# Last expert pair combined on chip, other rows read back during it, output stored from ScalarE, gate and up weights loaded in two halves

## The edit

Pair 15 of the first round isn't scattered. Its 128 rows are multiplied by a one-hot matrix `place` (128 slots by 512 tokens, made on VectorE) into six PSUM banks, the first two used twice, and VectorE adds the banks to `x_sb`. `y_scratch` is read back once pair 14 has been scattered, and is filled with zeros by one 4 MB transfer early in the kernel, as rows of pair 15 are no longer written. ScalarE issues the four output stores. The gate and up weights come in two halves of four row blocks each, with semaphores of their own, so a load moves 4 KB per partition where it moved 8 KB; a half's slot is free after its 16 matmuls. Later rounds, which this input doesn't need, combine every pair on chip.

```diff
+        zeros = ra[:, 0:2, :].rearrange("p f s -> p (f s)")
...
+        def on_chip(r, p):
+            return not isinstance(r, int) or p == PAIRS - 1
+        def mixes(r, p):
+            return 0 if isinstance(r, int) else r * PAIRS + p + 1 - PAIRS
+        def mix_banks(r):
+            return (pa[0], pt[0], pt[1], tab_bank, pa[1], h_bank) if isinstance(r, int) else (pa[0], pa[1])
...
-            def load_gate_up(e):
-                for m, v in enumerate((wg_v, wu_v)):
-                    sync.dma_start(slots[e % SLOTS][:, m * w:(m + 1) * w], v[e]).then_inc(gate_up_in[e // 2 % RING], 16)
+            def load_gate_up(e, halves=(0, 1)):
+                for h in halves:
+                    for m, v in enumerate((wg_v, wu_v)):
+                        o = h * w // 2
+                        sync.dma_start(slots[e % SLOTS][:, m * w + o:m * w + o + w // 2],
+                                       v[e][:, o:o + w // 2]).then_inc(gate_up_in[e // 2 % RING][h], 16)
...
+                if c == RING:
+                    sync.wait_ge(zero_ready, 1)
+                    sync.dma_start(y_dram.rearrange("(n p) d -> p n d", p=P),
+                                   zeros.unsqueeze(1).to_broadcast([P, 2 * TB, D])).then_inc(y_zeroed, 16)
...
+                    sync.wait_ge(res_added, TB)
                     sync.wait_ge(y_done, r * PAIRS)
                 for p in range(RING if isinstance(r, int) else 0, PAIRS):
-                    if p >= RING:
-                        sync.wait_ge(gu_done, r * PAIRS + p - RING + 1)
-                    load_gate_up(2 * p)
-                    load_gate_up(2 * p + 1)
+                    for h, freed in enumerate((gu_half, gu_done)):
+                        if p >= RING:
+                            sync.wait_ge(freed, r * PAIRS + p - RING + 1)
+                        load_gate_up(2 * p, (h,))
+                        load_gate_up(2 * p + 1, (h,))
                     if p >= RING:
                         sync.wait_ge(y_done, r * PAIRS + p - RING + 1)
                     load_down(2 * p)
                     load_down(2 * p + 1)
-            all_rounds(sync, weights)
-
-
-            sync.wait_ge(all_scattered, 1)
             y_v = y_dram.rearrange("(c t p) d -> c t p d", c=2, p=P)
-            for b in tb:
-                for c in range(2):
-                    sync.dma_start(res[:, b, c, :], y_v[c, b]).then_inc(res_in[b][c], 16)
-            o_v = out[0].rearrange("(t p) d -> t p d", p=P)
-            for b in tb:
-                sync.wait_ge(res_added, b + 1)
-                sync.dma_start(o_v[b], x_sb[:, b, :]).then_inc(out_stored, 16)
-            sync.wait_ge(out_stored, 16 * TB)
+            def round_(r):
+                weights(r)
+                if isinstance(r, int):
+                    sync.wait_ge(scattered, 16 * (PAIRS - 1))
+                    for b in tb:
+                        for c in range(2):
+                            sync.dma_start(res[:, b, c, :], y_v[c, b]).then_inc(res_in[b][c], 16)
+            all_rounds(sync, round_)
...
+                pool.memset(zeros, 0.0).then_inc(zero_ready, 1)
...
-                    scatter(r, p)
+                    if not on_chip(r, p):
+                        scatter(r, p)
             all_rounds(pool, round_)
-            rounds = pool.value_load(nr_i[0:1, 0:1], min_val=0, max_val=ROUNDS)
-            pool.wait_ge(scattered, rounds * (16 * PAIRS))
-            pool.tensor_tensor(carrier[0:1, 2:3], half_neg[0:1, 0:1], half_neg[0:1, 0:1], ALU.mult).then_inc(all_scattered, 1)
+            pool.wait_ge(out_stored, 16 * TB)
+            pool.tensor_tensor(carrier[0:1, 2:3], half_neg[0:1, 0:1], half_neg[0:1, 0:1], ALU.mult).then_inc(out_seen, 1)
...
+                if (g, f) == ('ga', 0):
+                    act_e.wait_ge(y_zeroed, 16)
...
+                if isinstance(r, int) and on_chip(r, p):
+                    act_e.activation(y_sb[:, 512:1024], po[1][:, :], ACT.Copy).then_inc(y_copied1, 1)
...
+            o_v = out[0].rearrange("(t p) d -> t p d", p=P)
+            rounds = act_e.value_load(nr_i[0:1, 0:1], min_val=0, max_val=ROUNDS)
+            for b in tb:
+                act_e.wait_ge(mix_added, rounds * (2 * TB * PAIRS) + 2 * b)
+                act_e.dma_start(o_v[b], x_sb[:, b, :]).then_inc(out_stored, 16)
...
-                pe.wait_ge(gate_up_in[p % RING], arrived(r, p, RING, 64))
+                if not isinstance(r, int):
+                    pe.wait_ge(mix_added, mixes(r, p) * (2 * TB) + MIX_BASE)
                 for k in range(KT):
+                    if k % (KT // 2) == 0:
+                        pe.wait_ge(gate_up_in[p % RING][2 * k // KT], arrived(r, p, RING, 64))
                     for s in range(2):
                         half = slice(s * CAP, (s + 1) * CAP)
                         last = pe.matmul(pa[u][half, :].rearrange("p (w f) -> p w f", w=2), x_t[:, u, k, half],
                                          expert_gu(2 * p + s)[:, :, k, :], start=(k == 0), stop=(k == KT - 1))
+                    if k == KT // 2 - 1:
+                        last.then_inc(gu_half, 1)
                 last.then_inc(gu_done, 1)
...
+            def mix(r, p):
+                n, m = r * PAIRS + p, mixes(r, p)
+                pe.wait_ge(y_copied0, n + 1)
+                pe.wait_ge(y_copied1, n + 1)
+                pe.wait_ge(place_ready, m + 1)
+                banks = mix_banks(r)
+                pe.wait_ge(idx_ready, n + 1)
+                for b in tb:
+                    for h in range(2):
+                        i = 2 * b + h
+                        if i >= len(banks):
+                            pe.wait_ge(mix_added, MIX_BASE + m * (2 * TB) + i + 1 - len(banks))
+                        pe.matmul(banks[i % len(banks)][:, :], place[:, b * P:(b + 1) * P], y_sb[:, h * 512:(h + 1) * 512],
+                                  start=True, stop=True).then_inc(mixed, 1)
...
+                    if on_chip(r, p):
+                        dve.tensor_scalar(slot_tok[half, j:j + 1], tab_bank[half, 3 * s:3 * s + 1], BIG, None, ALU.add)
...
+            def slot_places(r, p):
+                n, m = r * PAIRS + p, mixes(r, p)
+                dve.wait_ge(idx_ready, n + 1)
+                if not isinstance(r, int):
+                    dve.wait_ge(mixed, m * (2 * TB))
+                for b in tb:
+                    ins = dve.tensor_scalar(place[:, b * P:(b + 1) * P], cmask[:, :], slot_tok[:, p % LISTS:p % LISTS + 1], -float(b * P),
+                                            ALU.subtract, ALU.is_equal)
+                ins.then_inc(place_ready, 1)
+            def add_scattered(blocks):
+                for b in blocks:
+                    for c in range(2):
+                        dve.wait_ge(res_in[b][c], 16)
+                        ins = dve.tensor_tensor(x_sb[:, b, :], x_sb[:, b, :], res[:, b, c, :], ALU.add)
+                        if c == 0:
+                            link(ins)
+                    ins.then_inc(res_added, 1)
+            def add_mixed(r, p, blocks):
+                m, banks = mixes(r, p), mix_banks(r)
+                for b in blocks:
+                    if isinstance(r, int):
+                        dve.wait_ge(res_added, b + 1)
+                    elif b == 0:
+                        dve.wait_ge(mix_added, MIX_BASE + m * (2 * TB))
+                    for h in range(2):
+                        i, o = 2 * b + h, slice(h * 512, (h + 1) * 512)
+                        dve.wait_ge(mixed, m * (2 * TB) + i + 1)
+                        dve.tensor_tensor(x_sb[:, b, o], banks[i % len(banks)][:, :], x_sb[:, b, o], ALU.add).then_inc(mix_added, 1)
...
+                    if on_chip(r, p):
+                        slot_places(r, p)
                     gated_h(r, p)
                     if p + 1 < PAIRS:
                         x_features(r, p + 1)
                     if p + 3 < PAIRS:
                         indices(r, p + 3)
-                    y_half(r, p)
+                    if not on_chip(r, p):
+                        y_half(r, p)
+                    elif isinstance(r, int):
+                        add_scattered(tb[0:3])
+                        add_mixed(r, p, tb[0:2])
+                        add_scattered(tb[3:])
+                        add_mixed(r, p, tb[2:])
+                    else:
+                        y_half(r, p)
+                        add_mixed(r, p, tb)
```

More of the change, by code:

```diff
@@ L36 @@
 LISTS = 6
+MIX_BASE = 2 * TB * PAIRS - 2
 QUARTERS = 4
@@ L292, in build @@
         carrier = sb("carrier", [1, 4])
+        slot_tok, place = table(LISTS), table(S)
         idx = sb("idx", [P, LISTS, 2], U32)
@@ L325, in build @@
         chunk_in = [sem(f"chunk_in{c}") for c in range(NCH)]
-        gate_up_in = [sem(f"gate_up_in{j}") for j in range(RING)]
+        gate_up_in = [[sem(f"gate_up_in{j}_{h}") for h in range(2)] for j in range(RING)]
         down_in = [sem(f"down_in{j}") for j in range(RING)]
@@ L351, in build @@
```

(37 more changed lines are left out.)

## What the kernel has to compute

```python
def hier_moe(xn, w_rg, b_rg, w_re, b_re, w_g, w_u, w_d):
    ...
    out = jnp.zeros_like(xt)
    for g in range(N_GROUPS):
        h = jax.nn.silu(jnp.einsum('td,edf->tef', xt, wg[g])) * jnp.einsum('td,edf->tef', xt, wu[g])
        out = out + jnp.einsum('tef,efd->td', h * combine[:, g, :, None], wd[g])
    return out.reshape(B, S, D)
...
x = x + hier_moe(rms_norm(x, norm2_g[l]), ...)
```

## Where the time went without the edit

| | value |
|---|---|
| time, median of 3 runs | 661.21 us (660.57 to 662.63) |
| the profiled execution's own time | 659.43 us |
| its span | 657.6 us |
| PE busy | 559.0 us (85%) |
| DVE, ACT, POOL busy | 283.3, 167.0, 102.1 us |
| HBM read, written | 142.15 MB, 12.58 MB |
| VectorE copy of 128x512 out of PSUM, mean of 16 | 692 ns |

### Its profile

The page is one execution under the profiler, slowest core; times in us unless marked ns, Lnnn a source line. Parts: engine busy times, 40 slices in busy tenths (PEclk is TensorE's granted clock), DMA queues, the critical chain, the costliest instruction groups (busy, mean ns, idle before and its releaser), DMA issues.

```text
span 657.6 us, 7109 instructions
## 1 busy us (share of the span) xinstructions
PE 559.0 (85%) x2511; PEld 334.7 (51%) x2511; DVE 283.3 (43%) x654; ACT 167.0 (25%) x328; POOL 102.1 (16%) x152
## 2 busy tenths in 40 slices
PE   3499999889999999999898769999998897797820
PEld 2378777667777754454454553444443333342300
DVE  4658643882535354576764732223222222211105
ACT  5243556553536231222311200011100000000000
POOL 2610022242121000100101020311221111110000
PEclk9999999799999999999989858999998899798985
DMA  8803250330301543000006993999999999999619
GB/s 306 294 12 129 70 187 0 129 128 1 128 2 34 222 177 143 1 32 1 0 33 272 388 393 145 419 418 420 419 417 421 420 418 420 419 422 418 271 52 353
DMA packets 33894, 146.87 MB, mean 223 GB/s; under 512 B 6235, under 2 KB 6398, under 8 KB 21566
## 3 DMA queue, kind: packets, MB, share of 16 engines
q1 hardware_dynamic: 28542, 135.60, 51.8%
q0 software_dynamic: 4736, 8.66, 3.5%
q10 hardware_dynamic: 576, 2.10, 0.8%
HBM read 142.15 MB, written 12.58 MB: 235 GB/s over the span
## 4 chain that ended last, share of the span: by engine, by line
PE 20%; SPq 17%; DMA 9%; issue 3%; DVE 2%; ACT 1%; POOLq 0%; POOL 0%; ACTq 0%; DVEq 0%
SPq L504 11%; PE pa L1162 8%; SPq L507 5%; DMA ring<-in_w_expert_up 4%; PE pa L977 4%; PE po L1187 3%; DMA ring<-y_scratch 2%; DMA xn_scratch<-act_t 1%; PE pt L1151 1%; DMA work<-xn_scratch,idx 1%; PE ps L1141 1%; PE ps L1047 1%; PE pt L927 1%; PE po L1033 1%; SPq L567 1%
## 5 line engine op out<-in xcount | busy, mean ns | idle before, releaser
L1162 PE MATMUL pa<-upper,work 128*64 128x512 f32 x176 | 87.7, 656 | 19.6 <-DMA act_t<-in_w_expert_up 10.0
L977 PE MATMUL pa<-ring,upper 128*128 128x512 f32 x192 | 88.6, 606 | 0.0
L1162 PE MATMUL pa<-ring,work 128*64 128x512 f32 x256 | 84.7, 624 | 3.0 <-DMA ring<-in_w_expert_up 3.0
L1162 PEld LDWEIGHTS pa<-upper,work 128*64 128x64 f32 x176 | 25.9, 151 | 76.9 <-issue 75.1
L1583 DVE SCALAR_TENSOR_TENSOR memq<-memq,gw,pa 128x256 f32<-128x256 f32 x16 | 7.7, 480 | 130.8 <-ACT memq L891 130.8
L977 PE MATMUL pa<-ring_r 128*128 128x512 f32 x160 | 63.5, 397 | 0.0
L977 PE MATMUL pa<-x_sb_r,ring_r 128*128 128x512 f32 x128 | 53.9, 421 | 3.2 <-DVE ring_r L1489 3.2
L977 PEld LDWEIGHTS pa<-ring,upper 128*128 128x128 f32 x192 | 35.4, 194 | 40.0 <-issue 40.0
L977 PE MATMUL pa<-x_sb_r,act_t_r 128*128 128x512 f32 x128 | 51.0, 399 | 0.0
L977 PE MATMUL pa<-ring_r,memq_r 128*128 128x512 f32 x128 | 42.1, 406 | 7.7 <-DVE act_t_r L1483 7.7
L891 ACT ACTIVATE memq<-pa 128x256 f32<-128x256 f32 x16 | 6.1, 383 | 150.5 <-PE pa L1162 150.5
(11 more groups left out here) (216 smaller groups left out, 937.4 us busy)
## 6 DMA issues: line engine op xcount, KB each, us to landing
ring<-in_w_expert_down SPq DMA_DIRECT2D x16, 1024.0 KB, 26.0
ring<-in_w_expert_gate SPq DMA_DIRECT2D x16, 1024.0 KB, 23.2
ring<-in_w_expert_up SPq DMA_DIRECT2D x16, 1024.0 KB, 26.2
ring<-in_w_in SPq DMA_DIRECT2D x6, 2048.0 KB, 8.7
upper<-in_w_expert_gate SPq DMA_DIRECT2D x11, 1024.0 KB, 23.8
upper<-in_w_expert_up SPq DMA_DIRECT2D x11, 1024.0 KB, 26.2
upper<-in_w_expert_down SPq DMA_DIRECT2D x11, 1024.0 KB, 26.6
ring<-in_w_out SPq DMA_DIRECT2D x3, 2048.0 KB, 8.7
```

Source lines behind the costliest of these rows:

```text
L977: last = pe.matmul(dst[:, :], x, y, start=(i == 0), stop=(i == len(pairs) - 1))
L1162: last = pe.matmul(pa[u][half, :].rearrange("p (w f) -> p w f", w=2), x_t[:, u, k, half], expert_gu(2 * p + s)[:, :, k, :], start=(k == 0) ...
```

## On the chip

New time over old: 0.9905, so faster.

The changed kernel took 655.25 us (median of 4 runs, 651.88 to 655.7), against 660.89 us before in the same job. The ratio is 0.9905, with a 95% interval of 0.9878 to 0.9932: faster by about 6 us, where 17.7 were forecast. The profiled execution took 655.65 us, its span is 653.5 us (before 657.6).

A forecast was written before the change was run, and what follows sets the result against it. The weight stream was taken to bound the kernel up to pair 15, then the tail of scatter, readback, adds and store. The span would end at about 639, 19 us earlier; with 1 to 2 us allowed, 643.5 us, range 639 to 649.

The forecast's parts named there:

- 1 to 2 us of allowance: Added to the span's forecast end at about 639 us, for the zero fill and for contention: 1 to 2 us.
- The end: Close of the kernel: after the additions from PSUM the store takes 4 us, and the span ends at about 639.
- The scatter that the readback waits for: Tail: pair 14's scatter goes about 6 us earlier, takes under 6 us to the readback, which starts at 617.
- Readback and additions: Tail: readback from 617, last scattered addition at 632, then four additions from PSUM, about 2.8 us.
- Pair 15's work "near 624" and its mixing "near 629": Tail: pair 15's own work ends near 624 and its mixing near 629, both hidden under the readback.
- The stores: End of the tail: the output store takes 4 us behind the last addition.
- The 4 KB pieces should cost nothing.: Weight stream: half loads run as fast as whole ones, as the output projection's 4 KB rows ran at 420 GB/s.
- The stream 3.6 us earlier: First refill, during pair 0: it waits for 16 matmuls instead of 32, so the stream starts and ends 3.6 us earlier.
- Pair 15's first 16 matmuls before its second half: End of the weight stream: pair 15 may run 16 matmuls before its second half lands, another 3.6 us.
- The halves as a whole: Gate and up loads in halves: earlier stream and pair 15's early matmuls, 3.6 us each, counted as 7.2 us.
- The new tail as a whole: From scatter to store: readback waits for pair 14 alone, pair 15 is added from PSUM; counted as 11 us.
- The zero fill: Early in the kernel: 4 MB, some 10 us of DMA, should fall into the third slice, where the DMA engines are idle.

## Review

### Why the prediction was wrong

The direction was right, the size was not: 643.5 us was forecast, 655.25 us measured. The forecast span ended at 639, plus 1 to 2 us of allowance; the profiled one ended at 653.5. My terms had the last store landed at 638.8 us. Of the 14.7 us from there to 653.5, 7.2 lie behind the real landing, 2.1 in stores that took longer, and 5.4 in a last addition that ended later. Point by point:

- **The end (the step that failed).** I let the span end when the last store had landed, "and the store 4 us". The measured end was 7.2 us behind the landing. The largest single cause of the small gain is TensorE's pass over the seven later rounds: behind the first round each engine's program loops over them, and this input skips them all. In the kernel before, TensorE finished its work at 630.9 us and the pass at 636.9 us, hidden under the last pair's copy and scatter, with the readback, the additions and the stores still to come. The change adds the last pair's mixing matmuls to TensorE's work, which now ends at 635.7 us, and ends the last addition 13 us earlier, so the pass becomes the longest path: two of its branches took 4.26 and 8.68 us, it ended at 653.2 us, and the core at 653.5. With that pass left out on TensorE alone, the kernel took 649.65 us, 0.9827 of the kernel before, against 0.9905 with it: 0.0078 of 661 us, or 5.2 us, in which the sooner landing of the stores is included. That is under half of the 11.75 us that were missed; 649.65 is still 6.2 us above the forecast. With the last wait on SyncE, leaving the pass out brought 0.9862 to 0.982, 2.8 us, not clear of the noise. The rows for the pass were in the trace of before (3.46 us in one branch), in a line that counts as no busy time.
- **What the pass waited for.** The Trainium skill's page "Runtime: NRT & Kernel Launch" says, under "Instruction fetch mechanics", that a taken branch to a page of code outside the two that are held has to wait for a DMA of it. The trace agrees in kind: 16384-byte packets of the code queue lie inside both stalls, and none was left behind 600.6 us in the run without the pass. The other five skipped rounds took 0.75 us each, without a stall; which code was held at which branch, no run shows.
- **The last wait on GpSimd.** I gave it no cost. GpSimd's closing operation takes 3.2 us behind its last wait, where the span of the kernel before ended 0.4 us behind SyncE's. In the kernel before, moving the last wait to GpSimd cost 1.6 us (ratio 1.0034, 1.0013 to 1.0055). In the changed kernel it was hidden behind TensorE; moving it to SyncE gave 0.9862 (0.9811 to 0.9912), not clear of 0.9905.
- **The scatter that the readback waits for.** I took under 6 us from its issue to the readback, as for the last scatter before, and put the readback at 617. It started at 621.4, 8.6 us behind the scatter's issue. The last scatter before ran on idle DMA engines; pair 14's runs against pair 15's weights (DMA share 0.93 at 614 to 616 us). The list of DMA issues of before had the number, a median of 8.3 us over all 16 scatters.
- **Readback and additions.** 16.4 us from the readback's start to the last scattered addition, where I took 15.1. The readback wasn't the limit there: its last transfer landed at 634.05 us, 12.7 us behind its start, but VectorE had four of the eight additions from PSUM (632.90 to 635.38) in front of the last two scattered ones. I had counted only the four behind them; these took 2.4 us, where I took 2.8. The last addition ended at 640.2 instead of 634.8.
- **Pair 15's work "near 624" and its mixing "near 629".** The down weights had landed only at 623.6 us, the down matmuls ended at 627.4, and the mixing matmuls ran from 628.6 to 635.7 without a gap, 0.86 us for each of the eight banks. I had it hidden under the readback, and for VectorE's additions it was. But TensorE's work so ended 6.7 us later than forecast, and the pass over the skipped rounds began only then.
- **The stores.** The last one landed 6.0 us behind its issue instead of 4. Without TensorE's pass no store took more than 3.4.
- **"The 4 KB pieces should cost nothing."** Wrong. In all kernels with halves the stream ran at 412 to 414 GB/s, and at 420 in all with whole loads. Thirteen pairs are 13 x 6.29 MB = 81.8 MB, which is 198.5 us at 412 and 194.8 at 420: 3.7 us given back. Only gate and up, two thirds of the bytes, came in 4 KB rows; down kept 8 KB. I had judged it by 2 us of another load.
- **The stream 3.6 us earlier.** Right, and more. SyncE issued the first refill at 398.81 instead of 404.39 us, 5.6 us earlier: 3.4 us by releasing the first half behind 16 matmuls, 2.2 us because pair 0 itself began at 392.24 instead of 394.44. The second part I had not seen. 1.3 us of it come with the halves, and 0.9 us were there before: the store of the last normalised rows, which pair 0's gather needs, was issued that much earlier. Counted from the issue of that store, pair 0 began after 20.1 to 20.8 us in five profiles with halves and after 22.1 to 22.3 us in three with whole loads. The reason may be that smaller pieces of the weights let the other queues in sooner: that store took 7.2 to 7.8 us to land with halves, and 8.9 to 9.2 with whole loads. The Trainium skill's page "DMA: Bandwidth & Descriptors", under "Queues, rings and completion order", has each DMA engine take turns between queues, a whole packet at a time. The eight durations agree with that, but no run varied the size of the pieces alone, so the reason is argued only.
- **Pair 15's first 16 matmuls before its second half.** Right: with halves they ran from 612.65 us and the other 16 from 617.50, when the last weights had landed, so 3.7 us of gate and up matmuls followed the landing, where it was 7.2 us before.
- **The halves as a whole.** I counted 7.2 us. Put into the kernel before by themselves they brought it to 655.07 us, 0.9905 (0.9868 to 0.9942), or 6.2 us. The mechanism was right; that the size was right as well is in part luck, as two errors nearly cancel: 3.7 us lost to the slower stream, and about 2 us won by pair 0's earlier start.
- **The new tail as a whole.** I counted 11 us beside the halves. By itself it brought 654.03 us, 0.9909 (0.9885 to 0.9933), or 6 us (7 by the medians). In the profile the last addition did end 10.8 us earlier, but the span only 7.4 us; the other 3.4 us went for the most part to GpSimd's closing.
- **The sum.** The halves alone gave 6.2 us, the new tail alone 6, and both together 6 as well. In the profile with both, the new limit is TensorE's pass. The terms may be added only up to the point where another engine becomes the last to arrive, and I never asked which one that would be.
- **The zero fill.** Right: it was issued at 31.81 us into idle DMA time, and the experts' part began no later than before.

What stays open: why TensorE stalled twice, for 4.3 and 8.7 us, in the changed kernel, once, for 5.9 us, in the new tail with whole loads, and once, for 3.5 us, in the kernel before. In the longest stall the trace has two loads of code one behind the other (pieces at 641.4 and 641.7 us, and one at 646.3 us, 3.0 us after those had landed). The place of the code differs between these kernels, but no run varied that alone.

### What to carry to other kernels

A core ends when its last engine arrives, and loops that are skipped, branches and closing operations are time on that path though the profile does not count branches as busy. Before summing gains at the end of a kernel, list for each engine when its last instruction ends, branches included, and see which one the new end would meet. Take the duration of a transfer from transfers that ran against the same traffic, not from one that ran alone. And two gains that bring the same end forward are worth no more together than the distance to the engine that comes last then.

### What the runs showed of the hardware

- In the changed kernel a skipped round took 0.44 us on GpSimd, 0.56 on ScalarE, 0.65 on SyncE, 0.73 on VectorE and 0.75 on TensorE once the pass was under way. The first rounds took longer: 3.4 us on VectorE for the first, 5.0 and 9.2 us on TensorE for the first two, nearly all of it in two branches of 4.26 and 8.68 us inside which 16 KB pieces of code were loaded.
- GpSimd's closing operation took 3.2 us when it had waited last (3.19 us in the changed kernel, 3.26 us in the kernel before with the wait moved), SyncE's 0.01 us.
- From 560 to 580 us, with all 16 DMA engines full, the weights streamed at 412 to 414 GB/s in the five profiles in which gate and up came in rows of 4 KB, and at 420 in the three in which gate and up came in rows of 8 KB; down had 8 KB in all of them.
- A 512 KB store on ScalarE's queue, at about 372 to 381 us beside a stream of these weights, took 7.2 to 7.8 us to land with the 4 KB rows, and 8.9 to 9.2 us with the 8 KB rows.
